# A hand-written fill list for the vector engine's bit search, and page transfers issued in one run, in a two-layer hybrid decoder step

## The chip, the cores and the metric

The kernel runs on one core of one Trainium2 chip (trn2). The metric is the time of one execution in microseconds (us) on the device; lower is better. All arithmetic is in float32. Engines: PE is TensorE (matmuls), DVE is VectorE, ACT is ScalarE, POOL is GpSimd, SP is the sync engine, which here only issues transfers.

## What is computed

Two layers run on 512 prompt tokens and 8 sample tokens (one new token for each of 8 sequences with 2048 past tokens in a paged cache). Cut to what matters:

```
h = rms_norm(x, g_pre_mix)
q, k, v, qi, ki, wi, xp = split(h @ w_in); rope on q, k, qi, ki
score[i, j] = sum over 8 heads of relu(qi . ki) * wi        (j <= i)
sel = top_k(score, 128 prompt / 256 sample)
a = softmax attention of q over the selected k, v
m = pool_mixer(xp)                     (window means 2, 4, 8, 16, then w_pool)
x = x + rms_norm([a, m] @ w_out, g_post_mix)
x = x + rms_norm(conv_gated_ffn(rms_norm(x, g_pre_ffn)), g_post_ffn)
```

It also returns the new k, v, indexer keys and pool and conv states.

## The kernel before

Activations lie transposed: 128 features on the partitions, 520 tokens (512 + 8) along the free axis, as eight tiles `xT`, `hT`. Each engine has its own program, written out in order by hand for both layers (`layer(l)`), and the engines meet at semaphores (`Signal`). An engine executes its program strictly in order, so an operation that waits holds back everything behind it on that engine. `wait_alone` is a wait as an instruction of its own.

**The projection on PE.** After the k/v/indexer-key columns (`kv_mm`) come tiles of 128 output columns, each 16 matmuls of 260 tokens over eight input tiles: QI 0 to 3 (indexer queries), XP 0 to 3 (pooling input), Q 0 to 3. Their weights come by `load(c)` on SP, two tiles a load, into two alternating slots of `W`: load(1) and load(2) hold QI, load(3) holds XP 0 and 1, load(4) XP 2 and 3, load(5) and load(6) Q. `arrived(l, c)` is PE's wait for them (before XP 0: `arrived(l, 3)`).

**The index pages.** For the sample tokens the indexer keys of the paged cache are fetched: POOL gathers four parts into `STAGE` (in `moR`), SP writes each to HBM (`pages`, L505), and reads each back in two halves of 512 KB with another layout into `IK` (in `yR`, L514), eight transfers in all. PE uses them in `page_products` (L833), after XP 0 and the first eight dots.

**Scores for the prompt.** There are 24 dots, d = 0 to 23: query tile t = 1 + d // 8 (tile 0 needs no selection), head d % 8. For each, PE makes the product of 128 queries with 128 (t+1) keys (L870), and two matmuls of an XP tile beside it (L879); ACT applies relu into one of four buffers (L1206); DVE multiplies by the head's weight and adds into the score rows (`add_dots(d)`, L1516). ACT may run at most three dots ahead of DVE. The top 128 of a row are found in 16 rounds of two rank operations on DVE: `find` (max of 8, L1477) and `take` (match_replace, L1484); `finish` (L1490) makes the mask. A rank operation waits for the one before it.

**The bit search for the samples.** The 256th largest score of each sample is found bit by bit, in 33 steps (n = 0 to 32) on DVE. Step n makes a threshold (L1577, L1579), and counts the scores at or above it (L1546), and PE adds that count over the partitions in one small matmul (`count(s)`, L854); the next step starts from its result. PE's program holds count n right behind dot 11 + n and its XP matmuls for n = 0 to 12 (`SCORED` = 10), then, for n = 13 to 28, one behind every eight matmuls of the four Q tiles, the last three alone. Between the steps DVE does other work: dots 11 to 23 in steps 0 to 12, two rank operations in each of steps 5 to 12 and one in each of steps 13 to 32, and in some steps a rope of a Q tile (`ROPES`, L1465, L1468) or pooled rows (`POOLED`, L1597). Dots 8 to 10 come ahead of step 0. POOL's window sums (L649 to L658) follow the last XP tile. Rope 7 releases the four pool tiles on PE (L905), and these the attention.

**Attention.** 32 units i (query tile i // 8, head i % 8): PE scores (L973), DVE mask and maximum (L1681 or L1684, L1687), ACT exponential (L1235), DVE normalises the unit before (L1694), PE transposes (L982) and multiplies with the values (L992). Query tile 1 starts at unit 8. In units 0 to 15 DVE also does what is left of the rank operations: `rank(-(-len(ranks) // (2 * N_HEADS - i)))`, that is, two in units 0 to 13 and one in units 14 and 15. `picks` turn the threshold into a list of selected rows; unit 14 releases it, POOL gathers the rows, and PE needs them at unit 25 (L942). The output projection and the gated FFN follow (L747), most of the kernel's time and untouched.

Of the kernel before, what the change touches and what calls it, by code (L numbers as in the profile page):

```python
# [24 lines left out]
P = 128  # L25
# [3 lines left out]
N_HEADS, HD = 8, 64  # L29
TOPK_P, TOPK_S = 128, 256  # L30
# [113 lines left out]
UNITS = NT * N_HEADS  # L144
BITS = 31
SCORED = 10
ROPES = {21: (4,), 25: (5,), 29: (6,), 31: (7,)}
POOLED = {26: (0,), 27: (1,), 28: (2,), 30: (3,)}
DVE_STEPS = 231
# [3 lines left out]
PAGE_PARTS = 4  # L153
PART_DIMS = HD // PAGE_PARTS

def build(nc, A, O, scratch, pages):
# [28 lines left out]
    with ctx:  # L186
# [92 lines left out]
        IK = yR[:, 0:64 * P].rearrange("p (b j r) -> p b j r", b=NB, j=NPP)  # L279
# [64 lines left out]
        pages_out = [Signal(f"pages_out{i}", 16) for i in range(PAGE_PARTS)]  # L344
        pages_in = Signal("pages_in", 16 * 2 * PAGE_PARTS)
# [26 lines left out]
        tile_done = Signal("tile_done", TILES, 1)  # L372
# [86 lines left out]
        def wait_alone(eng, sem, value):  # L459

            eng.wait_ge(sem, value)
            eng.sem_inc(passed[eng.engine].sem, 1)
# [6 lines left out]
        def _(sp):  # L469
# [16 lines left out]
            def layer(l):  # L486
                def load(c):

                    if c == 0:
                        dst, src = wslot(0)[:, 0:KD * KVW], A["w_kv"][l]  # L490
                    elif c < 7:
                        dst, src = wslot(c)[:, 0:2048], A["w_pairs"][l, c - 1]
                    elif c == 7:
                        dst, src = wslot(c)[:, 0:512], A["w_pools"][l]
                    else:
                        dst, src = wslot(c)[:, 0:2048], A["w_outs"][l, c - C_WO]
                    sp.dma_start(dst, src).then_inc(w_in_slot[c % 2].sem, 16)
# [8 lines left out]
                                 ).then_inc(pages_out[q].sem, 16)  # L506
                wait_alone(sp, *kv_mm(l, 5))
                load(2)
                def pages_back(parts):
                    for q in parts:  # L510
                        wait_alone(sp, *pages_out[q](l, 16))
                        for g in range(2):
                            at = 64 * g + PART_DIMS * q
                            sp.dma_start(IK[at:at + PART_DIMS, :, :, :].rearrange("d b j r -> d (b j) r"),  # L514
                                         pages[:, q * PART_DIMS * P:(q + 1) * PART_DIMS * P].rearrange(
                                             "(c g) (d r) -> g d c r", g=2, r=P)[g]).then_inc(pages_in.sem, 16)
                pages_back(range(2))
                wait_alone(sp, *tile_done(l, 2))
                load(3)
                pages_back(range(2, PAGE_PARTS))  # L520
                wait_alone(sp, *tile_done(l, 4))
                load(4)

                wait_alone(sp, *nat_ready(l, 1))
                for t, name in ((0, "prompt"), (4, "sample")):
# [852 lines left out]
        def _(dve):  # L1378
# [39 lines left out]
            def layer(l):  # L1418
# [90 lines left out]
                def add_dots(d):  # L1509
                    t, h = 1 + d // 8, d % 8  # L1510
                    n = P * (t + 1)
                    sc = SCT[:, KEYS_BEFORE[t]:KEYS_BEFORE[t] + n]
                    dve.wait_ge(*dot_relu(l, d + 1))
                    if h:
                        dve.wait_ge(*dot_acc(l, d))
                    stt(sc, RB[:, d % 4, 0:n], WI[:, t, h:h + 1],  # L1516
                        sc if h else const("mask")[:, 384 - P * t:384 - P * t + n],
                        ALU.mult, ALU.add).then_inc(dot_acc.sem, 1)
                    if h == 7:
                        left[t] = dot_acc(l, d + 1)  # L1520
# [78 lines left out]
                    stt(DIFF[:, g, SEQ:TOK], XS[:, g, :], 1.0 / w - 1.0, prevs_all[:, l, 8 * g:8 * g + 8],  # L1599
                        ALU.mult, ALU.add).then_inc(diff_ready.sem, 1)  # L1600

                ranks = [(act_on, t, r) for t in (2, 3) for r in range(TOPK_P // 8) for act_on in (find, take)]
                ranks.insert(TOPK_P // 4, (finish, 2))
                ranks.append((finish, 3))

                def rank(n):
                    for _ in range(n):
                        act_on, *at = ranks.pop(0)
                        act_on(*at)

                for d in range(8, SCORED + 1):
                    add_dots(d)
                for n, step in enumerate(steps):
                    step()
                    d = SCORED + 1 + n
                    if d < 24:
                        add_dots(d)
                        rank(2 if d >= 16 else 0)
                    else:
                        rank(1)  # L1620
                    for j in ROPES.get(n, ()):
                        rope(j)
                    for g in POOLED.get(n, ()):
                        pooled(g)
# [71 lines left out]

                for i in range(UNITS + 1):
                    if i < 2 * N_HEADS:
                        rank(-(-len(ranks) // (2 * N_HEADS - i)))
                    if i < UNITS:  # L1700
                        if i and i % N_HEADS == 0:
                            dve.wait_ge(*sel_ready(l, i // N_HEADS))
                        masked(i)
                    if i in picks:
                        picks[i]()
                    if i >= 1:
                        normalised(i - 1)
# [216 lines left out]
```

## Time and profile before

| what | us |
|---|---|
| three executions | 1667.65, 1657.49, 1659.51 |
| median | 1659.51 |
| profiled execution (the first), on the device's clock | 1667.65 |
| its span, first to last instruction | 1665.8 |
| PE busy in the span | 1497.0 (90%) |
| DVE busy | 841.7 (51%) |
| ACT, POOL busy | 432.4, 144.2 |

### The profile page before, as it was taken

The page shows a single profiled execution, that of the slowest core. Times are in us where ns is not written, and L with a number is a line of the kernel's source. Part 1 is how long each engine was busy: PE and PEld are TensorE (multiplying, and loading weights), DVE is VectorE, ACT ScalarE, POOL GpSimd, SP SyncE. Part 2 cuts the span into 40 slices and gives each one's busy share as a digit, 9 for nine tenths or more (in the row PEclk, how much of TensorE's full clock was granted, in tenths as well). Part 3 has the DMA queues.
Part 4 walks back from the last instruction along what each step waited for, and adds up shares of the span by engine and source line. Part 5 has one row for each costly group of instructions (what it writes and reads, how often), then busy time and mean ns, then how long its engine had stood idle before and what let it go on. Part 6 is the DMA issues. An engine that isn't in the chain of part 4 may idle for free. (4 is left out here: it accounts for less than half of the span.)

```text
span 1665.8 us, 25466 instructions
## 1 busy us (share of the span) xinstructions
PE 1497.0 (90%) x9736; PEld 1286.5 (77%) x9736; DVE 841.7 (51%) x1716; ACT 432.4 (26%) x753; POOL 144.2 (9%) x160
## 2 busy tenths in 40 slices
PE   4999867999799999999998988598988999999995
PEld 3765744479699999999957556355888999999995
DVE  1137778342665655722132477854346565656221
ACT  3112022343422222522131120233333222224220
POOL 1000301200300000000040012030011000000002
PEclk8999965579899999999979999557789999999997
DMA  8970010102122222222259301010021222222221
GB/s 324 161 111 0 32 60 8 44 1 77 51 89 88 95 94 88 95 72 103 76 217 145 78 26 41 26 45 7 26 77 64 89 88 91 97 76 105 76 102 52
DMA packets 46317, 133.18 MB, mean 80 GB/s; under 512 B 6319, under 2 KB 25615, under 8 KB 38911
## 3 DMA queue, kind: packets, MB, share of 16 engines
q1 hardware_dynamic: 43423, 119.52, 24.9%
q0 software_dynamic: 2816, 12.62, 2.2%
q8 instruction: 50, 0.82, 0.2%
q14 instruction: 28, 0.23, 0.0%
HBM read 119.93 MB, written 12.82 MB: 80 GB/s over the span
## 5 line engine op out<-in xcount | busy, mean ns | idle before, releaser
L747 PE MATMUL ps<-moR_r,W_r 128*128 128x260 f32 x1408 | 286.2, 285 | 0.0
L747 PEld LDWEIGHTS ps<-moR_r,W_r 128*128 128x128 f32 x1408 | 219.2, 190 | 0.0
L747 PE MATMUL ps<-hT_r,QZC_r 128*128 128x260 f32 x896 | 185.0, 289 | 0.0
L747 PE MATMUL ps<-moR_r,QZC_r 128*128 128x260 f32 x704 | 146.7, 290 | 13.1 <-DVE hT_r L1764 12.8
L747 PEld LDWEIGHTS ps<-hT_r,QZC_r 128*128 128x128 f32 x896 | 143.0, 195 | 0.0
L747 PE MATMUL ps<-moR_r,SQ_r 128*128 128x260 f32 x704 | 142.1, 283 | 0.0
L747 PE MATMUL ps<-hT_r,SQ_r 128*128 128x260 f32 x704 | 140.5, 281 | 0.0
L734 PE MATMUL ps<-hT,W 128*128 128x260 f32 x576 | 139.1, 395 | 0.0
L747 PEld LDWEIGHTS ps<-moR_r,QZC_r 128*128 128x128 f32 x704 | 111.0, 193 | 16.7 <-issue 8.6
L734 PEld LDWEIGHTS ps<-hT,W 128*128 128x128 f32 x576 | 109.9, 195 | 16.9 <-issue 0.6
L1806 DVE TENSOR_TENSOR SEL<-ps,rstd 128x520 f32<-128x520 f32 x44 | 30.8, 700 | 155.1 <-PE ps L747 148.6
L747 PEld LDWEIGHTS ps<-moR_r,SQ_r 128*128 128x128 f32 x704 | 108.6, 189 | 0.1
L747 PEld LDWEIGHTS ps<-hT_r,SQ_r 128*128 128x128 f32 x704 | 108.2, 188 | 0.0
L1102 ACT ACTIVATE QZC_r<-W 128x1024 fp32r<-128x1024 f32 (+1 forms) x56 | 68.9, 1238 | 102.9 <-DMA W<-in_w_vals 63.8
L1102 ACT ACTIVATE moR<-ps 128x520 f32<-128x520 f32 (+4 forms) x96 | 46.2, 481 | 188.3 <-PE ps L747 176.2
L613 POOL TENSOR_TENSOR xT<-xT,moR 128x520 f32<-128x520 f32 x32 | 47.5, 1517 | 523.2 <-DVE moR L1413 523.2
L1396 DVE TENSOR_TENSOR TS<-TS,SQ 128x520 f32<-128x520 f32 x40 | 31.6, 790 | 113.7 <-ACT SQ L1138 112.0
L1344 ACT ACTIVATE SEL<-SEL 128x520 f32<-128x520 f32 x44 | 28.2, 641 | 228.8 <-DVE SEL L1817 228.8
L761 PE MATMUL ps<-W,hT 128*128 128x328 f32 (+1 forms) x160 | 62.4, 551 | 25.4 <-DMA W<-in_w_kv 18.5
L747 PE MATMUL ps<-yR_r,QZC_r 128*128 128x260 f32 x384 | 81.2, 294 | 0.0
L982 PEld LDWEIGHTS ps<-C,moR 128*128 128x128 f32 x160 | 24.8, 190 | 70.7 <-DVE moR L1694 47.0
L973 PE MATMUL ps<-kT,QQ 64*128 64x128 f32 (+3 forms) x128 | 77.4, 702 | 1.8 <-ACT hT L1222 1.8
(304 smaller groups left out, 2812.9 us busy)
## 6 DMA issues: line engine op xcount, KB each, us to landing
W<-in_w_gates SPq DMA_DIRECT2D x44, 512.0 KB, 3.3
W<-in_w_vals SPq DMA_DIRECT2D x44, 512.0 KB, 3.3
W<-in_w_downs SPq DMA_DIRECT2D x16, 1408.0 KB, 6.0
W<-in_w_pairs SPq DMA_DIRECT2D x12, 1024.0 KB, 7.7
pages_by_slot<-moR SPq DMA_DIRECT2D x8, 1024.0 KB, 5.0
yR<-pages_by_slot SPq DMA_DIRECT2D x16, 512.0 KB, 19.4
W<-in_w_outs SPq DMA_DIRECT2D x8, 1024.0 KB, 4.8
W<-in_w_kv SPq DMA_DIRECT2D x2, 1312.0 KB, 10.4
```

The source lines that it names most:

```text
L613: nc.gpsimd.tensor_tensor(xT[:, k, :], xT[:, k, :], mo[:, k, :], ALU.add).then_inc(x_ready.sem, 1)
L734: last = mm(ps[:, 2 * (g % 2) + f, 0:HT], lhsT(k), rhs[:, k, f * HT:(f + 1) * HT], start=(k == 0), stop=(k == nk - 1))
L747: last = mm(ps[:, 2 * (g % 2) + f, 0:HT], w(k), x(k)[:, f * HT:(f + 1) * HT], start=(k == 0 and n == 0), stop=(k == nk - 1 and n == 2))
L761: last = mm(ps[0:m, bank, 0:KVW], hT[:, k, t * P:t * P + m], wkv[:, k, :], start=(k == 0), stop=(k == KD - 1))
L973: mm(ps[:, i % 3, 0:P * (t + 1)], qT[rows, h % 4, t * P:(t + 1) * P], kT[rows, 0:P * (t + 1)], start=True, stop=True).then_inc(qk_mm.sem, 1)
L982: last = turn(ps[:, 4 + i % 2, kt * P:(kt + 1) * P], ARP[:, i % 4, kt * P:(kt + 1) * P], ident)
L1102: return nc.scalar.activation(out, in_, ACT.Copy)
L1344: nc.scalar.activation(GE[:, u, :], CV[:, u, :], ACT.Gelu_apprx_tanh).then_inc(gelu_done.sem, 1)
L1396: tt(SUM[:, :], (SUM if k >= 2 else SQ[:, 0])[:, :], squares_at(n, k), ALU.add).then_inc(sq_used.sem, 1)
L1806: tt(halves(G[:, u, 2:522]), main(0), halves(rstd[:, :]), ALU.mult).then_inc(gate_ev.sem, 1)
```

## The change

Two places. On SP, the eight transfers that read the pages back are issued in one run, and load(3) and load(4) after them; before, load(3) stood between the fourth and the fifth, load(4) behind the eighth.

On DVE, the three kinds of fill work (dots 8 to 15; dots 16 to 23 in turn with the first eight rank operations; all other rank operations) become one list, `fill`, from which each of the 33 steps takes `FILL[n]` = 2 items, 66 of 82; the attention units take the other 16, one in each. PE's, ACT's and POOL's programs are the same as before.

```diff
+FILL = [2] * 33
@@ SP
-                pages_back(range(2))
-                wait_alone(sp, *tile_done(l, 2))
-                load(3)
-                pages_back(range(2, PAGE_PARTS))
-                wait_alone(sp, *tile_done(l, 4))
-                load(4)
+                for q in range(PAGE_PARTS):
+                    wait_alone(sp, *pages_out[q](l, 16))
+                    for g in range(2):
...
+                for c in (3, 4):
+                    wait_alone(sp, *tile_done(l, 2 * (c - 2)))
+                    load(c)
@@ DVE
-                ranks = [(act_on, t, r) for t in (2, 3) for r in range(TOPK_P // 8) for act_on in (find, take)]
-                ranks.insert(TOPK_P // 4, (finish, 2))
-                ranks.append((finish, 3))
...
-                for d in range(8, SCORED + 1):
-                    add_dots(d)
+                fill = [lambda d=d: add_dots(d) for d in range(8, 16)]
+                ranks = [(act_on, 2, r) for r in range(TOPK_P // 8) for act_on in (find, take)] + [(finish, 2)]
+                ranks += [(act_on, 3, r) for r in range(TOPK_P // 8) for act_on in (find, take)] + [(finish, 3)]
+                ranks = [lambda a=a: a[0](*a[1:]) for a in ranks]
+                for d in range(16, 24):
+                    fill += [lambda d=d: add_dots(d), ranks.pop(0)]
+                fill += ranks
                 for n, step in enumerate(steps):
                     step()
-                    d = SCORED + 1 + n
-                    if d < 24:
-                        add_dots(d)
-                        rank(2 if d >= 16 else 0)
-                    else:
-                        rank(1)
+                    for _ in range(FILL[n]):
+                        fill.pop(0)()
@@ DVE, attention
                     if i < 2 * N_HEADS:
-                        rank(-(-len(ranks) // (2 * N_HEADS - i)))
+                        for _ in range(-(-len(fill) // (2 * N_HEADS - i))):
+                            fill.pop(0)()
```

DVE, first layer, kernel before, from count 5 (L1546) to count 6: what follows the count is dot 16 (the first with 512 columns; `SEL` holds the scores, `SQ` the relu buffers), then two rank operations.

```order
L1546 TENSOR_SCALAR yR,cols<-yR,candI 128x129 [waits dve_step]
L1516 SCALAR_TENSOR_TENSOR SEL<-SQ,WI,C 128x512 [waits dot_relu]
L1477 MAX M<-SEL 128x8 [waits dot_acc]
L1484 MATCH_REPLACE SEL<-M,SEL 128x384 [waits dve_step]
L1577 TENSOR_SCALAR candI<-ps,cols 128x1 [waits cnt_mm]
L1579 SCALAR_TENSOR_TENSOR candI<-candI,C 128x1 [waits dve_step]
L1546 TENSOR_SCALAR yR,cols<-yR,candI 128x129 [waits dve_step]
```

DVE, kernel after (its line numbers are 3 lower there), from count 4 to the dot of the step after: dot 16 and one rank operation, count 5, dot 17 and one.

```order
L1543 TENSOR_SCALAR yR,cols<-yR,candI 128x129 [waits dve_step]
L1513 SCALAR_TENSOR_TENSOR SEL<-SQ,WI,C 128x512 [waits dot_relu]
L1474 MAX M<-SEL 128x8 [waits dot_acc]
L1574 TENSOR_SCALAR candI<-ps,cols 128x1 [waits cnt_mm]
L1576 SCALAR_TENSOR_TENSOR candI<-candI,C 128x1 [waits dve_step]
L1543 TENSOR_SCALAR yR,cols<-yR,candI 128x129 [waits dve_step]
L1513 SCALAR_TENSOR_TENSOR SEL<-SQ,WI,SEL 128x512 [waits dot_acc,dot_relu]
L1481 MATCH_REPLACE SEL<-M,SEL 128x384 [waits dve_step]
```

Dot 16 has moved from behind count 5 to behind count 4, and of the two rank operations one is left.

PE at the same place, the same in both kernels (line numbers of before): count 4, dot 16 and its XP matmuls, count 5, dot 17.

```order
L854 MATMUL ps<-cols,C 128x1 [waits cnt_ready]
L870 MATMUL ps<-kiT,QQ 128x512 [waits dot_relu]
L879 MATMUL ps<-hT,W 128x260 [waits evac]
L879 MATMUL ps<-hT,W 128x260
L854 MATMUL ps<-cols,C 128x1 [waits cnt_ready]
L870 MATMUL ps<-kiT,QQ 128x512 [waits dot_relu]
```

PE has not moved: dot 16 stands behind count 4, for which it waits until DVE has made it.

SP, kernel before: the loads (`W<-in_w_pairs`) among the page transfers (`yR<-pages_by_slot`), from load(2).

```order
L497 DMA W<-in_w_pairs 128x2048 [waits kv_mm]
L514 DMA yR<-pages_by_slot 16x64x128 [waits pages_out0]
L514 DMA yR<-pages_by_slot 16x64x128
L514 DMA yR<-pages_by_slot 16x64x128 [waits pages_out1]
L514 DMA yR<-pages_by_slot 16x64x128
L497 DMA W<-in_w_pairs 128x2048 [waits tile_done]
L514 DMA yR<-pages_by_slot 16x64x128 [waits pages_out2]
L514 DMA yR<-pages_by_slot 16x64x128
L514 DMA yR<-pages_by_slot 16x64x128 [waits pages_out3]
L514 DMA yR<-pages_by_slot 16x64x128
L497 DMA W<-in_w_pairs 128x2048 [waits tile_done]
```

SP, kernel after, from the fourth page transfer on.

```order
L514 DMA yR<-pages_by_slot 16x64x128
L514 DMA yR<-pages_by_slot 16x64x128 [waits pages_out2]
L514 DMA yR<-pages_by_slot 16x64x128
L514 DMA yR<-pages_by_slot 16x64x128 [waits pages_out3]
L514 DMA yR<-pages_by_slot 16x64x128
L498 DMA W<-in_w_pairs 128x2048 [waits tile_done] x2
```

load(3) has moved behind four transfers; load(4) stands where it stood.

## Rows read from the trace of the kernel before

**Rows 1.** The page: the span.

```profile
span 1665.8 us, 25466 instructions
```

**Rows 2.** The chain that ended last, second layer: start us, us, what.

```profile
914.58 8.90 PE ps L734 x32
...
974.20 0.66 DVE SEL L1516
...
1077.17 0.76 DVE SEL L1484 x2
```

**Rows 3.** Timeline of DVE, one counting step: start us, us, engine, line, operation.

```profile
976.76 0.35 DVE L1546 TENSOR_SCALAR_CACHE_REDUCE yR<-yR,candI 128x129 f32<-128x129 f32 x1 [0.17 <-DVE candI L1579]
...
977.03 0.75 DVE L1516 SCALAR_TENSOR_TENSOR SEL<-SQ,WI,SEL 128x512 f32<-128x512 f32 x1
977.69 0.56 DVE L1477 MAX8 M<-SEL 128x8 f32<-128x384 f32 x1
...
978.93 0.21 DVE L1577 TENSOR_SCALAR candI<-ps,cols 128x1 int32<-128x1 f32 x1
...
979.67 0.35 DVE L1546 TENSOR_SCALAR_CACHE_REDUCE yR<-yR,candI 128x129 f32<-128x129 f32 x1 [0.17 <-DVE candI L1579]
```

**Rows 4.** Timeline of PE, second layer: count 4, dot 16, count 7, its dot, count 12.

```profile
969.02 0.28 PE L854 MATMUL ps<-cols,C 128*128 128x1 f32 x2
...
969.23 1.12 PE L870 MATMUL ps<-kiT,QQ 64*128 64x512 f32 x2
...
977.26 0.35 PE L854 MATMUL ps<-cols,C 128*128 128x1 f32 x2 [0.43 <-DVE yR L1546]
977.54 1.12 PE L870 MATMUL ps<-kiT,QQ 64*128 64x512 f32 x2
...
991.98 0.35 PE L854 MATMUL ps<-cols,C 128*128 128x1 f32 x2 [0.44 <-DVE yR L1546]
```

**Rows 5.** Timeline of DVE: the addition of dot 16.

```profile
971.02 0.92 DVE L1516 SCALAR_TENSOR_TENSOR SEL<-SQ,WI,C 128x512 f32<-128x512 f32 x1 [0.57 <-ACT SQ L1206]
```

**Rows 6.** Timeline of DVE: threshold operations of steps with one rank operation.

```profile
995.65 2.49 DVE L1579 SCALAR_TENSOR_TENSOR candI<-candI,C 128x1 int32<-128x1 int32 x1
...
1008.24 0.22 DVE L1577 TENSOR_SCALAR candI<-ps,cols 128x1 int32<-128x1 f32 x1 [0.34 <-PE ps L854]
...
1010.21 0.22 DVE L1577 TENSOR_SCALAR candI<-ps,cols 128x1 int32<-128x1 f32 x1 [0.40 <-PE ps L854]
```

**Rows 7.** Stretches, attention: us, busy of PE, PEld, DVE, ACT, POOL, PEclk, DMA, GB/s.

```profile
1055.00:1070.00 15.00, 8.49 (x25) 4.87 (x25) 12.62 (x41) 2.92 (x15) 0.00 (x0) 0.50 0.00 0
...
1095.00:1115.00 20.00, 20.00 (x55) 10.39 (x56) 12.25 (x34) 8.32 (x24) 8.71 (x10) 0.50 0.16 41
```

**Rows 8.** Timeline of DVE: unit 7 with two rank operations, unit 14 with one.

```profile
1077.17 0.09 DVE L1484 MATCH_VALUE_LOAD SEL<-M,SEL 128x8 f32 x1
...
1078.68 0.27 DVE L1681 TENSOR_TENSOR moR<-ps,C 128x128 f32<-128x128 f32 x1
...
1096.98 0.08 DVE L1484 MATCH_VALUE_LOAD SEL<-M,SEL 128x8 f32 x1
...
1097.64 0.41 DVE L1684 SCALAR_TENSOR_TENSOR moR<-SEL,ps 128x256 f32<-128x256 f32 x1
```

**Rows 9.** SP's issues of load(3) and page transfer 8; DMA: us to landing of each.

```profile
888.49 2.56 SPq L497 DMA_DIRECT2D W<-in_w_pairs  x1
W<-in_w_pairs SPq DMA_DIRECT2D x1, 1024.0 KB, 17.0
...
905.24 4.64 SPq L514 DMA_DIRECT2D yR<-pages_by_slot  x1
yR<-pages_by_slot SPq DMA_DIRECT2D x1, 512.0 KB, 18.1
```

**Rows 10.** Timeline of PE: four 260-column matmuls, twice.

```profile
1030.33 1.12 PE L787 MATMUL ps<-QZC,C 128*128 128x260 f32 x4
1034.83 2.06 PE L787 MATMUL ps<-QZC,C 128*128 128x260 f32 x4 [3.37 <-DVE TS L1465]
```

More of the change, by code:

```diff
@@ L508, in layer @@
                 load(2)
[L509 to L516, printed above, removed]
-                pages_back(range(2))
-                wait_alone(sp, *tile_done(l, 2))
-                load(3)
-                pages_back(range(2, PAGE_PARTS))
-                wait_alone(sp, *tile_done(l, 4))
-                load(4)
+                for q in range(PAGE_PARTS):
+                    wait_alone(sp, *pages_out[q](l, 16))
+                    for g in range(2):
+                        at = 64 * g + PART_DIMS * q
+                        sp.dma_start(IK[at:at + PART_DIMS, :, :, :].rearrange("d b j r -> d (b j) r"),
+                                     pages[:, q * PART_DIMS * P:(q + 1) * PART_DIMS * P].rearrange(
+                                         "(c g) (d r) -> g d c r", g=2, r=P)[g]).then_inc(pages_in.sem, 16)
+                for c in (3, 4):
+                    wait_alone(sp, *tile_done(l, 2 * (c - 2)))
+                    load(c)
                 wait_alone(sp, *nat_ready(l, 1))
@@ L1600, in pooled @@
                         ALU.mult, ALU.add).then_inc(diff_ready.sem, 1)
-                ranks = [(act_on, t, r) for t in (2, 3) for r in range(TOPK_P // 8) for act_on in (find, take)]
-                ranks.insert(TOPK_P // 4, (finish, 2))
-                ranks.append((finish, 3))
[L1606 to L1609, printed above, removed]
-                for d in range(8, SCORED + 1):
-                    add_dots(d)
+                fill = [lambda d=d: add_dots(d) for d in range(8, 16)]
[5 more added lines that the diff above has]
+                fill += ranks
                 for n, step in enumerate(steps):
                     step()
-                    d = SCORED + 1 + n
-                    if d < 24:
-                        add_dots(d)
-                        rank(2 if d >= 16 else 0)
-                    else:
-                        rank(1)
+                    for _ in range(FILL[n]):
+                        fill.pop(0)()
                     for j in ROPES.get(n, ()):
```

## The prediction

> **What bounds the kernel now.** I read the chain of waits first. It ends in the second layer, and in the stretch that the change touches it goes through PE for the tiles (the XP tile at 914.58), then through DVE: the dot additions and rank operations of the counting steps at 974, and match_replace in the attention units at 1077 [rows 2]. The span is 1665.8 us [rows 1]; the first layer runs the same program and is counted like the second. Next I read the DVE timeline of one counting step beside PE's: a step from count to count takes 979.67 - 976.76 = 2.91 us, DVE has no room in it [rows 3], and PE is idle 0.43 before its count matmul, released by DVE [rows 4]. Later, when only one rank operation is left in a step, the bound changes sides: DVE idles 0.34 to 0.40 for PE [rows 6]. In the attention units up to the 15th, each holds two rank operations and DVE is again the one that PE waits for; but from 1095 to 1115 PE is busy 20.00 of 20 us at a granted clock of 0.50, its lower level of 1.2 GHz [rows 7], so there the two are level.
>
> **The dots in the counting steps.** Step n of DVE issues count n. PE's queue reads: dot 11+n, two tile matmuls, count n, dot 12+n. Before, DVE adds dot 11+n behind count n: a dot that PE did before that count. After, steps 0 to 3 add dots 8 to 15 in pairs, and steps 4 to 11 add dot 12+n, which PE can't begin until the count just issued has been made. What was cover is now a round trip. From rows: count start on DVE to count on PE 977.26 - 976.76 = 0.50, on to the dot 977.54 - 977.26 = 0.28 [rows 3, 4]; dot start to the start of its addition on DVE, by way of the relu on ACT, 971.02 - 969.23 = 1.79 [rows 4, 5]; addition 977.69 - 977.03 = 0.66; one rank operation 0.62 (half of the pair, 978.93 - 977.69 = 1.24); and from the threshold operation L1577 to the next count 979.67 - 978.93 = 0.74 [rows 3]. Together 4.6 us in place of 2.9. DVE idles some 2.3 us in each, with the next bit step queued behind the waiting addition, so PE idles too.
> Eight such steps are 8 x 4.6 = 36.8. Before, PE makes count 4 at 969.02 and count 12 at 991.98, 23.0 later [rows 4]. So +14 (36.8 - 23.0). The steps before: in step 3 the second dot, 15, is already of the late kind, and DVE does two additions a step; I take +2.5, from 0 (all covered) to 4 (two steps wait). Sum +16.5, bounds +12 and +18.
>
> **The ranks that come forward.** 66 items go in the 33 steps, so 16 rank operations are left for the attention units where 30 were, 14 fewer. Steps 12 to 23 get two each on 384 columns: 0.27 from the count to the first, 1.24 for the pair and 0.74 are 2.25 us, against PE's period of 1.97 (DVE's threshold operations stand at 1008.24 and 1010.21) [rows 3, 6]: 12 x 0.28 = 3.4. The delay that DVE has today beside GpSimd's window sums (L1579 once takes 2.49 [rows 6]) only moves along, since those sums are released by the last XP tile. Steps 24 to 32 get 512-column pairs, 1078.68 - 1077.17 = 1.51 in place of one operation of 0.66 [rows 8]; DVE is the bound there, with the ropes and pooled rows in the same steps. Seven of them lie before rope 7: 7 x 0.85 = 6.0; step 24, which holds finish and a find where one take was, adds some 1: +7. Sum of both +10.5, bounds +7 (if half hides) and +14 (14 operations at 0.85, and more).
> All of it, 16.5 + 10.5 = 27 us, falls on rope 7's release of the pool tiles, which start the attention; there DVE waited 4 us for PE, so no rank work there can give it back.
>
> **The attention units.** Units 0 to 13 lose one operation, 1.51 - 0.66 = 0.85 each [rows 8]. Unit 0 lies under DVE's wait for PE. Units 1 to 7 gain about 0.8: 5.6. Units 8 to 13 gain only where PE isn't already the bound; PE is at its lower level and full from 1095 [rows 7], so two of six gain: 1.7. I take -7.3; bounds 5 (units 1 to 7 alone, partly) and 11.1 (13 x 0.85, PE at 2.4 GHz). The list of gathered rows is released by DVE in unit 14, and PE waits for the gather later, so that wait moves as the units do.
>
> **The clock.** In the eight long steps PE works some 2.4 of 4.6 us. At a like share (8.49 of 15) its clock was 0.50 [rows 7]. At 1.2 GHz four 260-column matmuls take 2.06 in place of 1.12 [rows 10]; by that a 512-column dot takes about 1 us longer, and it lies in the round trip: 8 x 1.05 = 8.4 if the clock is low throughout. But with slow matmuls PE is busy over 80% of a step, so it may swing: I take half, +4, bounds 0 and +10.
>
> **The page transfers and load(3).** On SP load(3), the weights of XP tiles 0 and 1, stands after all eight page transfers and no longer after four. Before, it was issued at 888.49, took 17.0 us to land (905.5), while PE asked at 914.58: 9 us in hand [rows 2, 9]. The eighth page transfer was issued at 905.24 (last of the x4 in a row) and landed 18.1 later, at 923.3 [rows 9]; DMA was never free in between. The same bytes in another order end at the same time, so load(3) now lands by 923.3, 8.7 late; if its bytes overlap with the last page transfer, 3 us earlier. PE's dots, which all of DVE, ACT and POOL wait for, are behind that wait: +8, bounds +5 and +10. The pages come 5 us earlier, and nobody asks for them until eight dots later: 0. Cover of load(4), half a tile phase and more, stays. PE's clock may dip after the wait, but at 1.12 for four [rows 10] the 32 matmuls of that tile's stretch would take less than 8.90 as well, so it dips there today: nothing more.
>
> **Sum** per layer: 16.5 + 10.5 - 7.3 + 4 + 8 = 31.7; twice 63.4. The profiled execution took 1667.65 (span 1665.8), so 1731; it was the slowest of three, 8.1 above their median of 1659.51, from which the sum gives 1723. A measurement of this kernel tells about 1% (17 us) from no change.
>
> **Rivals.**
> A, low clock throughout: the granted clock falls in the first long steps and stays at 0.50 through the steps that follow, 8.4 in place of 4 and some 3 for the tile matmuls of steps 12 and on: +7.5 a layer, 1738. For: the 0.50 at 57% busy. Against: a run of 32 tile matmuls took 8.90 us [rows 2], 0.28 each, where at 2.06 for four [rows 10] it would take 16.5, so the full clock came back inside it, and the tile matmuls of step 12 and on are as dense.
> B, a high clock in the units: DVE's shorter units keep PE denser, it holds 1.00 from unit 8, so they give 11.1, and the long steps stay at full clock: -3.8 - 4, twice: 1707.
> C, load(3) isn't late: -16, 1707. For: load(3) today passes in 17.0 where a page transfer of half its size needs 18.1 [rows 9], so order need not be strict. Against: it landed behind the transfers issued before it. The Trainium skill (DMA: Bandwidth & Descriptors, section on queues, rings and completion order) says that completion is not first in, first out per issuing engine, since a later transfer's data may finish before an earlier one's. By that load(3) could be early here; the row of its landing gives no sign that it gains more than 1 or 2 us.
> D, the other side: what counts is DVE's work, not its order. If the dots of steps 4 to 11 were there when DVE asks, the 14 operations would cost 14 x 0.62 = 8.7 in the steps, of which idle of 0.34 in twelve steps hides 4.1, and give 11.1 in the units, with load(3) hidden: -6.5 a layer, 1646 (within 1%, or just beyond it). It decides at the point where PE reaches dot 12+n before DVE has done its count; PE's queue has them the other way round, in order, so this needs the queue to be read wrongly.
>
> **How the numbers follow.** Forecast 0.62, with its own range 1709 to 1737 (bounds of the dots and load(3)); A 0.16; B 0.11; C 0.07; D 0.04. The range 1697 to 1748 takes in A, B and C with their bounds and leaves D and a doubly bad clock out. D is split between within 1% and faster, and a sum of all low bounds (12 + 7 - 11.1 + 0 + 5 = 13 a layer, 1685) is still slower: slower 0.95, same 0.03, faster 0.02.
>
> **What would show it.** In the profile after: DVE's additions of the eight 512-column dots each with 2 us or more of idle, released by ACT's relu; PE idle 1 to 2 us before each count there; steps of 4.6 to 5.7 us; the clock between 0.5 and 1.0 in them. PE waiting 5 to 10 us for the transfer into W ahead of XP tile 0. Units 1 to 7 near 1.7 us each. It would be wrong if the additions find their dots ready, if the count phase grows by less than 20 us a layer, or if PE's wait at XP tile 0 is absent.

## The result, and the profile after

The kernel after takes 1723.99 us (median of 4 runs, 1722.38 to 1726.21; the profiled one, 1719.61, is not among them); the kernel before, run beside it, 1662.14 (4 runs, 1657.49 to 1667.65, the profiled one among them and the longest). The ratio is 1.0371, with a 95% interval of 1.0334 to 1.0409. The forecast was 1723.0.

The profiled execution of after took 1719.61 us, against 1667.65 for that of before: 52.0 longer, some 10 less than between the medians, because one is the shortest of its runs and the other the longest. To see where, the two traces are cut at events that both have: the first count matmul on PE (count 0), counts 4, 12 and 24, the first pooled product (which ends the counting steps), and the first of the sample products near the end of the attention. Each length is a difference of two start times in PE's timeline.

| section, us | before, layers 1 / 2 | after, layers 1 / 2 | longer by |
| --- | --- | --- | --- |
| up to count 0 (in layer 2 from the sample products of layer 1) | 141.5 / 597.4 | 147.0 / 607.2 | 5.5 / 9.8 |
| counts 0 to 4 | 8.4 / 8.4 | 10.4 / 10.4 | 2.0 / 2.0 |
| counts 4 to 12 | 22.8 / 23.0 | 43.9 / 42.8 | 21.1 / 19.8 |
| counts 12 to 24 | 28.7 / 28.7 | 32.0 / 32.7 | 3.3 / 4.0 |
| count 24 to the pooled products | 21.8 / 21.5 | 28.8 / 28.5 | 7.0 / 6.9 |
| pooled products to sample products | 140.0 / 137.0 | 126.4 / 121.3 | -13.6 / -15.7 |

The rest of the program is the same length (486.6 and 486.4 from layer 2's sample products to the end), and the last column sums to 52.1.

First the span, and the costliest-groups row for the matmuls to which both late waits belong (busy, mean ns, then idle before and its releaser):

```profile
span 1717.8 us, 25466 instructions
...
L731 PE MATMUL ps<-hT,W 128*128 128x260 f32 x576 | 146.5, 410 | 15.5 <-DMA W<-in_w_pairs 14.9
```

This is load(3): two waits, 14.9 us in all, where the kernel before has none. In the timelines of SP and PE, second layer:

```profile
900.01 31.83 SPq L514 DMA_DIRECT2D yR<-pages_by_slot  x8
931.94 5.55 SPq L498 DMA_DIRECT2D W<-in_w_pairs  x2
```

```profile
948.64 9.96 PE L731 MATMUL ps<-hT,W 128*128 128x260 f32 x32 [9.82 <-DMA W<-in_w_pairs]
```

SP is held for 32 us by the eight page transfers in a row, and only then issues load(3). PE starts XP tile 0 after 9.82 us of idle, where it had 9 in hand [rows 2, 9].

The long steps, in PE's timeline of the second layer (counts 4 to 7 on L851, dots on L867, tile matmuls on L876):

```profile
1006.13 0.35 PE L851 MATMUL ps<-cols,C 128*128 128x1 f32 x2 [1.26 <-DVE yR L1543]
1006.42 1.12 PE L867 MATMUL ps<-kiT,QQ 64*128 64x512 f32 x2
1007.47 1.14 PE L876 MATMUL ps<-hT,W 128*128 128x260 f32 x4
1010.58 0.35 PE L851 MATMUL ps<-cols,C 128*128 128x1 f32 x2 [1.97 <-DVE yR L1543]
1010.86 1.12 PE L867 MATMUL ps<-kiT,QQ 64*128 64x512 f32 x2
1011.92 1.93 PE L876 MATMUL ps<-hT,W 128*128 128x260 f32 x4
1015.10 0.56 PE L851 MATMUL ps<-cols,C 128*128 128x1 f32 x2 [1.25 <-DVE yR L1543]
1015.59 2.07 PE L867 MATMUL ps<-kiT,QQ 64*128 64x512 f32 x2
1017.59 2.10 PE L876 MATMUL ps<-hT,W 128*128 128x260 f32 x4
1020.70 0.56 PE L851 MATMUL ps<-cols,C 128*128 128x1 f32 x2 [1.01 <-DVE yR L1543]
```

and beside it DVE:

```profile
1005.63 0.35 DVE L1543 TENSOR_SCALAR_CACHE_REDUCE yR<-yR,candI 128x129 f32<-128x129 f32 x1 [0.17 <-DVE candI L1576]
1005.91 0.08 DVE L1543 DVE_READ_ACCUMULATOR yR<-yR,candI 128x1 f32 x1
1008.21 0.75 DVE L1513 SCALAR_TENSOR_TENSOR SEL<-SQ,WI,C 128x512 f32<-128x512 f32 x1 [2.22 <-ACT SQ L1203]
1008.88 0.55 DVE L1474 MAX8 M<-SEL 128x8 f32<-128x384 f32 x1
1009.35 0.20 DVE L1574 TENSOR_SCALAR candI<-ps,cols 128x1 int32<-128x1 f32 x1
...
1018.32 0.75 DVE L1513 SCALAR_TENSOR_TENSOR SEL<-SQ,WI,SEL 128x512 f32<-128x512 f32 x1 [3.37 <-ACT SQ L1203]
```

One turn reads so: DVE issues count 4 at 1005.63, PE makes it at 1006.13 and starts dot 16 at 1006.42, ACT's relu passes it on, and DVE, idle for 2.22 us, adds it at 1008.21. The bit step queued behind that addition issues the next count, for which PE has been idle 1.97. Both engines wait in turn; before, PE waited 0.43 and DVE not at all [rows 3, 4]. The step takes 4.45 us. From 1012 on matmuls are slower (2.07 for a dot in place of 1.12), DVE's idle time before an addition is 3.37 us, and a step takes 5.60 to 5.67. Thirteen of the sixteen late additions of the two layers wait 3.37 us, three 2.22. The windows over the eight steps (busy of PE, PEld, DVE, ACT, POOL, then the granted clock) give the clock:

```profile
158.00:201.00 43.00, 34.94 (x62) 16.35 (x60) 15.41 (x51) 5.50 (x11) 0.34 (x1) 0.51 0.00 0
1006.00:1049.00 43.00, 33.38 (x65) 16.03 (x65) 15.82 (x53) 5.50 (x11) 1.31 (x2) 0.57 0.01 2
```

A mean of 0.51 and 0.57 says that nearly all of it lies on the lower level, 1.2 GHz. It doesn't last: the eight tile matmuls of step 12 take 3.81 us, and the next four pass in 1.12.

```profile
1049.32 3.81 PE L731 MATMUL ps<-hT,W 128*128 128x260 f32 x8
...
1053.15 1.12 PE L731 MATMUL ps<-hT,W 128*128 128x260 f32 x4
```

Steps 24 to 32, with 512-column pairs:

```profile
1088.30 0.35 PE L851 MATMUL ps<-cols,C 128*128 128x1 f32 x2 [1.64 <-DVE yR L1543]
...
1091.82 0.35 PE L851 MATMUL ps<-cols,C 128*128 128x1 f32 x2 [1.30 <-DVE yR L1543]
```

PE waits 1.3 to 1.6 us for these counts, in steps of 3.52 us.

The attention shrinks by twice what was forecast. It can be cut once more, at DVE's first operation on the list of rows in unit 14 (L1669, L1658 in after), behind which DVE has the same work in both kernels. In the second layer that cut stands at

```profile
1098.43 0.27 DVE L1669 SCALAR_TENSOR_TENSOR SQ<-SQ 16x128 f32<-16x128 f32 x1
```

in before and at

```profile
1158.65 0.27 DVE L1658 SCALAR_TENSOR_TENSOR SQ<-SQ 16x128 f32<-16x128 f32 x1
```

in after. The second profile of each kernel is that of e8 and e9 below.

| attention, us, layers 1 / 2 | rank operations in the units | up to unit 14's list | behind it | granted clock behind it |
| --- | --- | --- | --- | --- |
| before | 30 | 57.4 / 56.2 | 82.6 / 80.8 | 0.62 / 0.65 |
| before, second profile | 30 | 57.3 / 56.3 | 79.1 / 80.8 | 0.67 / 0.65 |
| after | 16 | 49.8 / 48.6 | 76.6 / 72.7 | 0.66 / 0.71 |
| after, second profile | 16 | 50.0 / 49.8 | 76.7 / 73.6 | 0.70 / 0.81 |

Up to the list the units give 6.5 to 7.6 us, which is the forecast's 7.3. The rest, 6.0 and 8.1 in the first pair of profiles and 2.4 and 7.2 in the second, comes from behind it, in the second layer by the windows

```profile
1098.43:1179.19 80.76, 72.87 (x285) 43.66 (x283) 35.08 (x90) 30.39 (x74) 16.87 (x18) 0.65 0.10 27
```

in before and

```profile
1158.66:1231.38 72.72, 67.61 (x282) 40.69 (x280) 35.12 (x90) 30.27 (x74) 16.84 (x18) 0.71 0.10 30
```

in after, in which DVE is busy for the same 35.1 us.

### The profile page after: what moved, and what is told of

It reads as the page before. It is cut to its first block, busy times and chain, and to the rows that moved or that the text cites. A ratio compares the mean times of both kernels' runs of the same rounds, so it can differ in the third digit from the quotient of the medians.

```text
span 1717.8 us, 25466 instructions
## 1 busy us (share of the span) xinstructions
PE 1523.5 (89%) x9736; PEld 1296.1 (75%) x9736; DVE 835.3 (49%) x1716; ACT 431.8 (25%) x753; POOL 143.5 (8%) x160
## 4 chain that ended last, share of the span: by engine, by line
PE 73%; DVE 12%; issue 4%; SPq 4%; DMA 3%; POOL 2%; ACT 2%; DVEq 0%; POOLq 0%; ACTq 0%
PE ps L744 49%; SPq L514 3%; PE ps L970 3%; PE ps L867 3%; PE ps L989 3%; PE ps L758 3%; DMA W<-in_w_pairs 2%; DVE SEL L1481 2%; POOL xT L610 2%; PE ps L876 2%; PE ps L830 2%; DVE M L1474 2%; PE ps L731 2%; PE ps L979 2%; DMA PT<-in_page_table 1%
## 5 line engine op out<-in xcount | busy, mean ns | idle before, releaser
L731 PE MATMUL ps<-hT,W 128*128 128x260 f32 x576 | 146.5, 410 | 15.5 <-DMA W<-in_w_pairs 14.9
L731 PEld LDWEIGHTS ps<-hT,W 128*128 128x128 f32 x576 | 114.6, 204 | 34.2 <-DMA W<-in_w_pairs 15.1
L744 PEld LDWEIGHTS ps<-moR_r,QZC_r 128*128 128x128 f32 x704 | 111.0, 193 | 16.7 <-issue 8.6
L851 PEld LDWEIGHTS ps<-cols,C 128*128 128x128 f32 x128 | 25.0, 234 | 67.0 <-issue 65.6
L970 PE MATMUL ps<-kT,QQ 64*128 64x128 f32 (+3 forms) x128 | 73.0, 664 | 1.8 <-ACT hT L1219 1.8
```

The costliest lines, as they stand in the source:

```text
L731: last = mm(ps[:, 2 * (g % 2) + f, 0:HT], lhsT(k), rhs[:, k, f * HT:(f + 1) * HT], start=(k == 0), stop=(k == nk - 1))
L744: last = mm(ps[:, 2 * (g % 2) + f, 0:HT], w(k), x(k)[:, f * HT:(f + 1) * HT], start=(k == 0 and n == 0), stop=(k == nk - 1 and n == 2))
L970: mm(ps[:, i % 3, 0:P * (t + 1)], qT[rows, h % 4, t * P:(t + 1) * P], kT[rows, 0:P * (t + 1)], start=True, stop=True).then_inc(qk_mm.sem, 1)
```

## The experiments

Each kernel was timed against the kernel before, run beside it. "Round trip" is the theory of the prediction.

**e1, SP's order alone.** The kernel before with this edit:

```diff
-                pages_back(range(2))
-                wait_alone(sp, *tile_done(l, 2))
-                load(3)
-                pages_back(range(2, PAGE_PARTS))
...
+                for q in range(PAGE_PARTS):
+                    wait_alone(sp, *pages_out[q](l, 16))
...
+                for c in (3, 4):
+                    wait_alone(sp, *tile_done(l, 2 * (c - 2)))
+                    load(c)
```

> The kernel before with only the SP order of the change: load(3) behind all eight page transfers. Theory (load(3) is late, and nothing behind it gives the time back): PE waits 5 us in the first layer and 10 us in the second for the transfer into W ahead of XP tile 0, as after the whole change, so +15 us, 1677, ratio 1.009. Rival (the wait is covered later, as DVE's work or the attention takes it up): ratio 1.000 to 1.003. Rival C of the prediction (load(3) not late): no wait at PE, ratio 1.000.

Measured: ratio 1.0099, interval 1.0074 to 1.0123. PE's idle time for that transfer is 13.7 us in the group row (14.9 in after), 8.05 of it in the second layer:

```profile
L730 PE MATMUL ps<-hT,W 128*128 128x260 f32 x576 | 142.9, 403 | 14.8 <-DMA W<-in_w_pairs 13.7
```

Some 16 us, and nothing later gives them back. The forecast's term (8 a layer) stands, rival C falls. The Trainium skill (DMA: Bandwidth & Descriptors, section on queues, rings and completion order) says that a later transfer may finish ahead of an earlier one; in after load(3) gained nothing from that. The eighth page transfer was issued at 926.70 and took 19.4 us, so it landed at 946.1; load(3) was issued at 931.94 and took 16.7, so it landed at 948.6, behind it, and released PE. The two rows of transfers, with the us to landing:

```profile
yR<-pages_by_slot SPq DMA_DIRECT2D x1, 512.0 KB, 19.4
```

```profile
W<-in_w_pairs SPq DMA_DIRECT2D x1, 1024.0 KB, 16.7
```

**e2, the dots ahead again.** The kernel after with

```diff
-FILL = [2] * 33
+FILL = [1] * 5 + [2] * 28
-                fill = [lambda d=d: add_dots(d) for d in range(8, 16)]
+                for d in range(8, SCORED + 1):
+                    add_dots(d)
+                fill = [lambda d=d: add_dots(d) for d in range(SCORED + 1, 16)]
```

> The kernel after, with dots 8 to 10 added ahead of the first counting step again and dot 11+n in step n, so that no dot is asked for before PE's queue has reached it; SP's order and the one rank operation beside each 512-column dot stay as after. Theory (the round trip): DVE's idle ahead of the additions goes, counts 4 to 12 take 19 to 23 us in place of 42.8, the clock stays at 1.00 there, and the time is 1724 - 2 x 22 = 1680, within 1672 to 1686. Rival (what costs is the work that came forward, or a clock that stays low): at most 10 us come back, 1714 or more.

Measured: ratio 1.0032, interval 1.0007 to 1.0057. Against the 1.0371 of after that is 3.4%, some 56 us, more than expected. Counts 4 to 12 take 18.1 and 18.3 us, below the 19 to 23 expected and also below the 22.8 and 23.0 of before, since each of these steps has one rank operation where before has two. PE has no idle time ahead of its counts, and DVE takes dots as they stand:

```profile
982.02 1.12 PE L867 MATMUL ps<-kiT,QQ 64*128 64x512 f32 x2
983.07 1.15 PE L876 MATMUL ps<-hT,W 128*128 128x260 f32 x4
984.11 0.35 PE L851 MATMUL ps<-cols,C 128*128 128x1 f32 x2
```

```profile
983.61 0.35 DVE L1543 TENSOR_SCALAR_CACHE_REDUCE yR<-yR,candI 128x129 f32<-128x129 f32 x1 [0.17 <-DVE candI L1576]
983.88 0.08 DVE L1543 DVE_READ_ACCUMULATOR yR<-yR,candI 128x1 f32 x1
983.88 0.75 DVE L1513 SCALAR_TENSOR_TENSOR SEL<-SQ,WI,SEL 128x512 f32<-128x512 f32 x1
```

Against the second block of after above: the 2.22 us between count and addition are gone. Counts 4 to 12 give back 25.8 and 24.5 us, counts 0 to 4 another 2.0 in each layer.

**e3, only PE's queue turned round.** DVE's program is that of after to the last instruction:

```diff
                       kiT[rows, 0:P * (t + 1)], start=True, stop=True).then_inc(dot_mm.sem, 1)
+                    if d > SCORED + 1:
+                        counts.pop(0)()
                    k = d % KD
...
-                    elif d > SCORED:
+                    elif d == 23:
                        counts.pop(0)()
```

> The kernel after with DVE's program left alone and only PE's queue turned round: from dot 12 on the count comes behind dot 12+n and ahead of the tile matmuls, no longer ahead of dot 12+n. Theory (the place in PE's queue makes the round trip): steps 4 to 11 fall from 4.5-5.7 us to 2.4-3.2 us each, and the time is 1724 - 2 x 20 = 1684, within 1674 to 1694. Rival (DVE's order by itself is what costs, wherever PE has the count): 1714 or more.

Measured: ratio 1.0086, interval 1.0061 to 1.0111; 2.9% or 47 us below after. Counts 4 to 12 take 22.2 us in both layers, where the same DVE program took 43:

```profile
986.06 1.12 PE L867 MATMUL ps<-kiT,QQ 64*128 64x512 f32 x2
988.15 0.35 PE L851 MATMUL ps<-cols,C 128*128 128x1 f32 x2 [0.97 <-DVE yR L1545]
988.37 1.12 PE L878 MATMUL ps<-hT,W 128*128 128x260 f32 x4
989.42 1.12 PE L867 MATMUL ps<-kiT,QQ 64*128 64x512 f32 x2
```

So it isn't the order of DVE's work by itself that costs, and not its amount, but that a dot was asked for which stood behind the count in PE's queue. e2 cures it from DVE's side, e3 from PE's.

**e4, more work for PE.** The kernel after, with matmuls whose result nobody reads:

```diff
+                    if d > 16:
+                        pe.wait_ge(*evac(l, XP_T + 3))
+                        for f in range(2):
+                            mm(ps[:, f, 0:HT], const("rot"), hT[:, k, f * HT:(f + 1) * HT], start=True, stop=True)
```

> The kernel after with two more 260-column matmuls into a PSUM bank that nobody reads, behind the tile matmuls of dots 17 to 23, where PE is idle for 1.0 to 2.0 us. Theory (the low clock in the long steps is owed to PE's idle time, and lengthens the round trip by 1 us a step): with PE busier, more of the steps 5 to 11 run at a granted clock of 1.00 and take 4.5 in place of 5.6 us, and the time falls by 6 to 14 us, to some 1714, ratio 1.031. Rival (the clock doesn't react, or PE's work simply adds): 0 to +8, 1724 to 1732, ratio 1.037 or more.

Measured: ratio 1.0293, interval 1.0265 to 1.0321, so 0.8% or some 13 us below after, with seven more pairs of matmuls in each layer. Counts 4 to 12 take 36.6 and 39.1 us in place of 43.9 and 42.8. In the first layer the windows show 0.86 where after had 0.51:

```profile
160.00:196.00 36.00, 29.54 (x92) 18.66 (x92) 16.24 (x55) 5.50 (x11) 1.07 (x1) 0.86 0.03 5
```

The added matmuls (L883) lie where PE was idle, and the dot is back at 1.12 us:

```profile
1016.05 1.12 PE L867 MATMUL ps<-kiT,QQ 64*128 64x512 f32 x2
1017.10 1.14 PE L876 MATMUL ps<-hT,W 128*128 128x260 f32 x4
1018.08 1.04 PE L883 MATMUL ps<-hT,C 128*128 128x260 f32 x4
1020.28 0.35 PE L851 MATMUL ps<-cols,C 128*128 128x1 f32 x2 [1.16 <-DVE yR L1547]
```

Filling PE's idle time thus brought most of the long steps back to the higher level: steps 5 to 11 take 4.5 to 4.8 us in the first layer, while in the second two of them still take 6.11 and 5.47. The low clock is owed at least in part to that idle time, and 4 to 7 us a layer of its cost could be given back this way.

**e5, the ranks alone.** e2 with SP's order of before: of the change only the rank operations that come forward are left (18 for the units in place of 30).

> The kernel e2 (dots added early, one rank operation beside each 512-column dot, two in each step from 13 on) with SP's order of before, so that of the change only the rank operations that come forward are left. Theory (the ranks by the sections measured so far: 4.7 us less in counts 4 to 12, 3.8 more in 12 to 24, 7.5 more from there to the pool tiles, 12 less in the attention): -5 to -6 a layer, 1651, ratio 0.993, within 0.988 to 0.997. Rival (the prediction's own term of 7.3 for the attention is right, and the 12 to 16 seen in the profile of after came by chance): -1.5 a layer, 1659, ratio 0.998.

Measured: ratio 0.9952, interval 0.9937 to 0.9967, some 8 us faster than before. The counting steps from 0 to the pooled products cost +7.1 us in the first layer (88.8 for 81.7) and +6.7 in the second, the attention gives 6.9 and 10.3. So this part of the change is a small gain, within the theory's range though below its 12 us. Up to unit 14's list the attention takes 50.4 and 48.8 us (7.0 and 7.4 less than before), behind it 82.7 and 77.9 (0.1 more and 2.9 less): the twelve operations give their price in the units and in the first layer nothing besides.

**e6, the units alone.** The kernel before with

```diff
-DVE_STEPS = 231
+DVE_STEPS = 217
...
+                ranks = ranks[:-14]
```

It leaves out the last seven of the 16 rounds for the fourth query tile, so its selection there isn't the full one.

> The kernel before, with the last seven pairs of max and match_replace of the fourth query tile left out (so the selection of that tile is cut short): the counting steps stay as they are, the attention units hold 16 rank operations in place of 30. It measures the units' term alone. By the prediction's working 7.3 us a layer go, 1647, ratio 0.991. By the profile of after 12 to 15 a layer go, 1632 to 1638, ratio 0.982 to 0.986, with the granted clock at 1.00 in units 8 to 12 where it was 0.50.

Measured: ratio 0.9852, interval 0.9829 to 0.9875, which is 24.7 us or 12.3 a layer; the prediction's term was 7.3. The attention section takes 125.9 and 125.7 us: 49.3 and 49.1 up to unit 14's list (8.0 and 7.1 less than before, where the prediction has 7.3), and 76.5 and 76.6 behind it (6.1 and 4.2 less). So what the prediction's working counted is there in its size, and something else comes on top. The expectation laid that to the clock in units 8 to 12, and there the granted clock is indeed higher. Second layer:

```profile
1066.00:1096.00 30.00, 27.72 (x234) 16.52 (x230) 21.88 (x62) 15.61 (x46) 8.31 (x9) 0.94 0.10 28
```

The like stretch of before, counted from the pooled products, has 0.61, and its last part 0.50 [rows 7]:

```profile
1078.00:1108.00 30.00, 27.19 (x202) 15.17 (x201) 23.57 (x68) 10.60 (x35) 3.54 (x4) 0.61 0.03 6
```

But this alone isn't what shortens the section. The like stretch of e3, which has as few rank operations in its units, has 0.73,

```profile
1103.50:1133.50 30.00, 27.75 (x192) 15.62 (x189) 18.49 (x55) 13.02 (x39) 8.58 (x10) 0.73 0.10 28
```

and its attention is as short as e6's, 125.5 and 125.1 us. The units do pass faster there in e6, but behind unit 14's list PE then stands idle for 14.9 and 15.5 us, in e3 for 8.6 and 8.9.

**e7, two ranks a step up to step 23.** The kernel before with

```diff
-                        rank(1)
+                        rank(2 if n < 24 else 1)
```

> The kernel before with two rank operations a step in steps 13 to 23 in place of one, and one from 24 on as before: 11 operations come forward, none of them into the steps of the ropes. Theory (each price as measured: the 384-column pairs cost 0.3 us a step there, the 512-column ones of steps 24 and on would cost 0.9, the units give about 0.85 each and more by the clock): +3.5 in steps 13 to 23, 0 behind, -9 in the units, so -5.5 a layer, 1651, ratio 0.993, within 0.988 to 0.996. Rival (a pair in a step is never cheaper than in a unit): ratio 0.999 to 1.003.

Measured: ratio 0.997, interval 0.995 to 0.9989, between the two expectations and in neither. Two things missed. The steps cost more: 512-column operations now come earlier, step 21 is 1.4 us longer and some of the later ones 0.5, and counts 12 to 24 took 4.4 and 4.6 us more where 3.5 was expected. And its attention took 133.1 and 138.1 us, in the second layer no shorter than before with 11 operations fewer: up to unit 14's list it gained 6.1 and 2.3 (the second at a mean granted clock of 0.56, where before has 0.62), and behind the list it was 0.7 shorter and 3.4 longer.

**e8, e9, second profiles.** After and before once more, without an edit.

> The kernel after once more, for a second profile of it. In its first profile DVE has no long stop in the 384-column attention units, where the kernel before and the experiments e1 to e4 have one of 8 us, or two of 5, that ends 1.2 to 2.8 us behind the last gather issue of GpSimd; e3 and e4 run the same DVE program. Theory (the stop comes and goes with the execution): a stop in at least one layer now, and the attention section at 125 us or more there. Rival (the kernel after never has it): none again, and 121 to 126 us. The counting steps should repeat within 1 us a layer.

> The kernel before once more, for a second profile of it, since its first one was the longest of its runs. Theory (the attention section differs between executions with the granted clock and with DVE's stop): counts 0 to 24 repeat within 0.5 us a layer, while the section from the pool tiles to the sample products lies between 130 and 140 us. Rival (the 137 and 140 us of the first profile are what it always takes): both within 1 us of these.

Measured: after 1722.12 us, before 1663.12. After's counting steps repeat (10.4, 43.9, 32.0, 28.8 in the first layer; 10.4, 43.9, 33.5, 27.2 in the second, where one step more was at the low clock, so that counts 4 to 12 differ by 1.1), and its attention takes 126.7 and 123.4 (the 125 expected with a stop wasn't reached in the second layer). Before's takes 136.4 and 137.0, where the first profile had 140.0 and 137.0. The stop is there this time, in both layers; in the second:

```profile
1181.95 0.56 DVE L1673 SCALAR_TENSOR_TENSOR moR<-SEL,ps 128x384 f32<-128x384 f32 x1 [6.81 <-remote]
```

This pair of profiles is 59.0 us apart, and its attention 9.7 and 13.6, where the first pair has 52.0, 13.6 and 15.7. So the attention gives more than 7.3 in both pairs, but its size differs by up to 4 us from pair to pair. What the stop itself costs these don't tell, as the clock differed too.

**e10 to e12, keeping PE busy in the attention.** The kernel before (e12: e5) with the scores matmul of some units issued again ahead of itself:

```diff
+                    for _ in range(1 if 3 <= i < 16 else 0):
+                        mm(ps[:, i % 3, 0:P * (t + 1)], qT[rows, h % 4, t * P:(t + 1) * P],
+                           kT[rows, 0:P * (t + 1)], start=True, stop=True)
```

In e11 the first line has `range((3 if i < 8 else 1) if i < 16 else 0)`.

> The kernel before, with the scores matmul of units 3 to 15 issued twice into the same bank, so PE does 13 more matmuls a layer and nothing else changes. Theory (the 0.50 from unit 8 on is owed to PE's idle time beside DVE's two rank operations, as in e4): the granted clock holds 1.00 for some or all of units 8 to 22, which saves 0.8 to 1.3 us a unit: -5 to -12 us a layer, 1640 to 1655, ratio 0.985 to 0.994. Rival (the clock stays at 0.50 there all the same): each added matmul costs 0.6 to 1.2 us where PE is the bound, +5 to +9 a layer, ratio 1.006 to 1.011.

> The kernel before, with the scores matmul four times in units 0 to 7 (where PE is idle most) and twice in units 8 to 15. Theory: as e10, with the clock back at 1.00 before unit 8: ratio 0.983 to 0.992, below e10. Rival (more work in units 0 to 7 only lengthens DVE's wait for the scores there): +3 to +8 us a layer, ratio 1.004 to 1.010.

> e5 (rank operations brought forward, dots early, SP's order of before) with the doubled scores matmul of e10: the version that could beat both kernels. Theory (the gains of e5 and e10 add, in part): ratio 0.980 to 0.992, below e5's 0.995. Rival (the units are no longer short of PE work once the rank operations are gone, so the added matmuls only cost): ratio 0.998 or more.

Measured: e10 0.9969 (0.9943 to 0.9995, between its two expectations), e11 1.002 (0.9996 to 1.0043), e12 0.9907 (0.9887 to 0.9927). In e10 the clock held for some 30 us in the second layer and half as long in the first:

```profile
269.00:289.00 20.00, 17.09 (x115) 10.28 (x110) 14.55 (x41) 6.77 (x22) 1.57 (x2) 0.84 0.01 2
1087.00:1117.00 30.00, 26.25 (x142) 15.17 (x138) 22.90 (x63) 14.82 (x44) 8.59 (x10) 1.00 0.10 28
```

and the attention took 139.3 and 133.6 us. The second is 3.4 below both profiles of before; the first lies between them (140.0 and 136.4), so it shows neither gain nor cost. With fewer rank operations in the units (e12) it held in both layers; in the second, from 1082 on,

```profile
1082.00:1106.00 24.00, 22.62 (x111) 12.85 (x109) 18.98 (x54) 13.85 (x41) 8.78 (x10) 1.00 0.13 35
```

against 0.59 over the like stretch of e5:

```profile
1095.00:1119.00 24.00, 22.71 (x68) 11.37 (x65) 13.07 (x37) 10.40 (x29) 12.39 (x14) 0.59 0.20 56
```

The attention of e12 takes 123.0 and 126.4 us, that of e5 133.1 and 126.7. So the clock in these stretches doesn't carry over one to one: in the second layer, at 1.00 for 0.59, nothing was gained, as e12 came to unit 14's list 4.5 us later and made up 4.8 behind it; in the first it came 3.1 later and made up 13.2. e12 is the fastest version that computes everything, 0.9% or 15 us below the kernel before. e11 missed both of its expectations too: 32 added matmuls a layer in place of 13 held the clock no longer than in e10, its attention takes 138.7 and 137.0 us, and its interval includes no change.

## Why the prediction was right, and where it was not

- **The round trip: right, in place and size.** DVE's idle of 2.22 us ahead of a late addition at full clock (2.3 forecast; 3.37 at the low one), released by ACT's relu, PE's idle of 1.0 to 2.0 us, and steps of 4.45 us where 4.6 was worked out. Steps 0 to 3 cost 2.0 (2.5). e2 and e3 take it away from either side and get back 56 and 47 us.
- **The clock in the steps: right in kind, too small.** Half of the steps were taken to be slow, +4. In the first layer seven of eight ran at 5.6 to 5.7 us, in the second six, each 1.15 us above 4.45: 8 and 7. Rival A had this much (8.4 in the steps), but its second half, a low clock that stays after them, isn't there: one slow stretch of tile matmuls, 3.81 for 2.00, in step 12. Steps 4 to 11 cost 21.1 and 19.8 in all, against a forecast of 18.
- **The ranks brought forward: right in sum.** 3.3 and 4.0 for 3.4, 7.0 and 6.9 for 7. The steps themselves are less even than "12 x 0.28": step 12, with the slow tile, is 1.1 longer, step 13 is 1.3 shorter in the first layer, and step 21 is 1.5 longer.
- **load(3): right in the mean.** 8 a layer was forecast; PE waited 5.1 and 9.8, and e1 alone costs 16.5.
- **The attention: the term that failed.** "I take -7.3; bounds 5 and 11.1". The profiles have -13.6 and -15.7, and -9.7 and -13.6; e6 measures -12.3 a layer, beyond the bound. The working was right as far as it went: up to unit 14's list the section gains 6.5 to 7.6 us in after and 8.0 and 7.1 in e6. The step that failed is the last one, "so that wait moves as the units do": everything behind unit 14 was taken to keep its length, since no operation leaves it. It didn't keep it. In the ten layers profiled with 16 rank operations in the units (after, e3, e4, e6, e8) the part behind the list takes 72.7 to 79.5 us, median 76.5; in the six with 30 (before, e1, e9) 78.0 to 82.6, median 80.8. The mean granted clock there is 0.66 to 0.81 in after and 0.62 to 0.67 in before. In the first pair of profiles PE's idle time there is also 2.8 us shorter in each layer, as DVE has no stop in after; in the second pair it is longer (9.2 and 14.8 for 8.6 and 7.9), and the higher clock outweighs it.
- **Units 8 to 13 and rival B.** The list product on PE, beside unit 8, comes 5.2 and 4.9 us earlier (5.6 forecast for units 1 to 7), so units 8 to 13 give some 2.5 where 1.7 was taken: near it, and far from rival B's 11.1. B's clock, 1.00 from unit 8 on, is there in part: in three of after's four profiled layers it stands at 1.00 for some 13 us, about units 10 to 15, where in before it does for some 8, and then falls back to 0.50; only in the fourth, and in e6, does it stay longer.
- **The range.** The two bounds that it names, those of the dots and of load(3), reach 1708 and 1730; the 1737 is higher than they give.
- **The anchor: the second error, in the other direction, so the hit is partly luck.** The sum, 63.4, was set on 1659.51, the median of three runs, by way of taking 8.1 off the profiled execution's 1667.65. In the runs beside the experiments the kernel before had medians of 1667.3 (17 runs), 1668.6 (22) and 1665.5 (23), so the profiled execution was an ordinary one. From profile to profile the change costs 52.0 in the first pair and 59.0 in the second. By layer the forecast had 31.7; the first pair shows 25.3 and 26.8, the second 31.5 and 27.3. So the sum was 5 to 11 us too large, since the attention gave more than forecast and the steps cost only a little more, and the anchor was too low, by 4 against before's second profile and by 6 to 9 against the larger medians. The forecast met the median to 1 us. With only one of the two errors, taken at their largest, it would have been 7 to 12 us off, still in its own range of 1709 to 1737.

What stays open: why the part behind unit 14 gets shorter when rank operations leave the units ahead of it. It doesn't always: e2 and e5 (18 operations left) have 79.2 and 71.4, and 82.7 and 77.9 us there, e7 (19 left) 81.9 and 84.1. The clock and the stops differ between the two layers of one execution, and no run holds one of them fixed. Open too is why the first four runs of before are faster than the later ones.

## What to carry to other kernels

When an engine's fill-in work is reordered, compare each item with the place of its producer in the other engine's queue, and not with its age: an item that stands behind the very instruction which the consumer has just issued turns cover into a round trip, here 2.2 to 3.4 us of idle on one engine and 1 to 2 on the other, eight times a layer. A stretch in which PE idles may cost twice, by the wait and by the clock; and a term for a section needs a line for what lies behind the last operation that changes, where here 2 to 8 us a layer came off with no operation added or removed. A higher clock in a window isn't yet a shorter section: compare the section's ends. Take several runs of the kernel before as anchor for a forecast: a median of three was 6 to 9 us below that of 20.

## What the runs showed of the hardware

- Matmuls that nobody needs made two kernels faster: seven pairs a layer in the long steps (1.0293 for 1.0371), 13 matmuls a layer in e12 (0.9907 for e5's 0.9952).
- In all profiles but the first one of after, DVE stops in the 384-column attention units, mostly for 8 us or for 5 twice (2 to 11 over all; in the first layer of e11 the profile lays most of it to PE). In before, second layer, with GpSimd's last gather issue ahead of the end of the stop:

```profile
1126.88 0.56 DVE L1684 SCALAR_TENSOR_TENSOR moR<-SEL,ps 128x384 f32<-128x384 f32 x1 [8.00 <-remote]
```

```profile
1124.65 0.95 POOL L669 DMA_INDIRECT yR<-in_kv_rows,IDX  x1 [0.30 <-issue]
```

In before and in after's second profile it ends 2 to 4 us behind the start of the last gather issue. What DVE waits for there isn't in the profile ("remote"), and no run was made for it; its cause is open.
